# Score products of the forgetting-attention heads with 128 contraction rows instead of 68

### Which function is being tuned?

```python
def blocked_causal_attention(q, k, v, scale, decay=None):
    ...
        s = jnp.einsum("bhqd,bhkd->bhqk", q[:, :, q0:q1], k[:, :, :q1],
                       preferred_element_type=jnp.float32) * scale
        if decay is not None:
            s = s + decay[:, :, q0:q1, None] - decay[:, :, None, :q1]
...
        p = jax.nn.softmax(s, axis=-1)
        outs.append(jnp.einsum("bhqk,bhkd->bhqd", p.astype(v.dtype), v[:, :, :q1]))
```

### What was edited?

The two attention calls get their number of contraction rows from one table; FoX goes from 68 to 128. Rows 68 to 127 of `qT` and `kT` are filled with a second copy of the first 60 rows of the head. So that the score stays what it was, the first 60 of the 64 query rows are stored at 0.0625 instead of 0.125; the last four keep 0.125. The scale is now a per-partition operand of the activation that stores the queries. Each FoX pair has four more loads, of 60 rows each. The MLA call is as before.

```diff
-            k.act("activation", out=st_[:, 0:n], in_=C.bank[bk][:, 0:n], func=AF.Copy, scale=0.125, r=[("bank", bk)], w=[SG])
+            k.act("activation", out=st_[:, 0:n], in_=C.bank[bk][:, 0:n], func=AF.Copy, scale=C.qsc[:, 0:1], r=[("bank", bk), "qsc"], w=[SG])
...
                 jobs.append((x, 2, qT[s_][64:68, :, a:b], qx, ["QFx"], ("qT", (s_, x, 1))))
                 jobs.append((x, 3, kT[s_][64:68, :, a:b], kx, ["KFx"], ("kT", (s_, x, 1))))
+                jobs.append((x, 2, qT[s_][68:128, :, a:b], q3[0:60, :, a:b], ["QF"], ("qT", (s_, x, 2))))
+                jobs.append((x, 3, kT[s_][68:128, :, a:b], k3[0:60, :, a:b], ["KF"], ("kT", (s_, x, 2))))
...
-    ATT = [(None, None, C.Vf, 68, 1.0, 0), (None, None, C.Vm, 96, 96 ** -0.5, 512)]
+    ATT = [(None, None, C.Vf, 128, 1.0, 0), (None, None, C.Vm, 96, 96 ** -0.5, 512)]
...
+    c["c_qsc"] = np.where(np.arange(128) % 64 < 60, 0.0625, 0.125).astype(np.float32)[:, None]
```

More of the change, by code:

```diff
@@ L332, in setup @@
     C.c_padcol = k.dram_in("c_padcol", [128, 1])
+    C.c_qsc = k.dram_in("c_qsc", [128, 1])
     C.c_row = k.dram_in("c_row", [CR_N])
@@ L357, in setup @@
     C.padcol = k.sb("padcol", [128, 1], F32)
+    C.qsc = k.sb("qsc", [128, 1], F32)
     C.rowm = k.sb("rowm", [128, NT, NE], F32)
@@ L371, in setup @@
     k.dma(C.padcol[:], C.c_padcol, w=["padcol"])
+    k.dma(C.qsc[:], C.c_qsc, w=["qsc"])
     C.xidx = k.sb("xidx", [128, MT], I32)
```

### What did one profiled run look like?

The page is one execution under the profiler, slowest core; times in us unless marked ns, Lnnn a source line. Parts: engine busy times, 40 slices in busy tenths (PEclk is TensorE's granted clock), DMA queues, the critical chain, the costliest instruction groups (busy, mean ns, idle before and its releaser), DMA issues.

```text
span 6180.0 us, 123407 instructions; the slowest of 8 cores (6130.2 to 6180.0 us)
## 1 busy us (share of the span) xinstructions
PE 4978.1 (81%) x39164; PEld 2779.7 (45%) x39164; DVE 2053.7 (33%) x4088; ACT 3294.6 (53%) x3962; POOL 1410.5 (23%) x1464
## 2 busy tenths in 40 slices
PE   5798999998879995677467899999888799847730
PEld 3444555544434443455233455555444344435520
DVE  5542100111114655232683401111111165543258
ACT  4535777789982331223353377777999433212221
POOL 3330000000002433343451200000000134343458
PEclk8796555589999997889698855555999899978965
DMA  6544212233323545887873422221432344369978
GB/s 177 145 130 86 48 31 41 58 63 61 71 46 99 90 110 101 264 307 255 246 248 108 126 42 52 46 56 35 85 66 41 81 92 111 79 171 310 332 267 272
DMA packets 400570, 780.17 MB, mean 126 GB/s; under 512 B 205989, under 2 KB 276517, under 8 KB 375040
## 3 DMA queue, kind: packets, MB, share of 16 engines
q1 hardware_dynamic: 308640, 509.74, 29.1%
q0 software_dynamic: 91296, 262.54, 17.5%
HBM read 602.82 MB, written 330.06 MB: 151 GB/s over the span
## 4 chain that ended last, share of the span: by engine, by line
PE 67%; DMA 12%; DVE 9%; issue 7%; ACT 2%; POOL 1%; another core or an unknown queue 1%; SPq 1%; DVEq 0%; POOLq 0%; ACTq 0%
PE psall L207 67%; DVE lnx L207 3%; DMA out<-lnx 2%; DMA wm_top<-WB,widx 2%; DVE lst L207 1%; DMA wm<-WB 1%; ACT pb L207 1%; DMA orow<-OR 1%; DMA wm_top<-WB 1%; DMA yb<-YG,yidx 1%; POOL lmv L207 1%; DMA wkr<-w_in 0%; DMA kT<-KFx 0%; DVE zr L207 0%
## 5 line engine op out<-in xcount | busy, mean ns | idle before, releaser
L207 ACT ACTIVATE pb<-psall 128x1024 bf16<-128x1024 f32 (+1 forms) x2256 | 2188.9, 1069 | 463.2 <-PE psall L207 426.6
L207 PE MATMUL psall<-qT,kT 68*128 68x512 bf16 (+6 forms) x4896 | 1852.7, 478 | 43.2 <-DMA vv<-Vf 25.8
L207 PEld LDWEIGHTS psall<-vv,pb 128*128 128x128 bf16 x17952 | 1086.4, 117 | 1083.7 <-issue 1042.9
L207 PE MATMUL psall<-vv,pb 128*128 128x65 bf16 x17952 | 1225.2, 220 | 83.8 <-DVE pb L207 16.5
L207 DVE TENSOR_TENSOR pb<-pb,cmask 128x256 bf16<-128x256 bf16 (+1 forms) x656 | 150.3, 263 | 2228.8 <-ACT pb L207 2227.3
L207 ACT ACTIVATE sg<-psall 128x512 bf16<-128x512 f32 (+1 forms) x288 | 160.0, 561 | 625.4 <-PE psall L207 501.4
L207 PEld LDWEIGHTS psall<-qT,kT 68*128 68x128 bf16 (+1 forms) x4896 | 405.0, 117 | 81.8 <-issue 68.5
L207 DVE TENSOR_TENSOR tt<-psall,sg 128x512 f32<-128x512 f32 (+1 forms) x288 | 182.9, 643 | 444.8 <-PE psall L207 287.9
L207 POOL TENSOR_TENSOR mT<-tt,tt 128x512 bf16<-128x512 f32 (+1 forms) x144 | 184.0, 1278 | 623.4 <-DVE tt L207 537.3
L207 PE MATMUL psall<-xT,wm 128*128 128x256 bf16 x1536 | 211.1, 305 | 116.6 <-DVE xT L207 43.3
L207 POOL DMA_DIRECT2D wgm_top<-w_in x16 | 9.1, 570 | 1271.4 <-DVE zr L207 1271.4
(11 more groups left out here) (205 smaller groups left out, 6124.3 us busy)
## 6 DMA issues: line engine op xcount, KB each, us to landing
YG<-ys SPq DMA_DIRECT2D x96, 1024.0 KB
Hs<-lnx SPq DMA_DIRECT2D x132, 512.0 KB
lnx<-Hs SPq DMA_DIRECT2D x131, 512.0 KB
WB<-w_moe POOLq DMA_DIRECT2D x32, 1536.0 KB
wm_top<-WB SPq DMA_DIRECT2D x16, 1536.0 KB
wm<-WB SPq DMA_DIRECT2D x16, 1536.0 KB
lnx<-x SPq DMA_DIRECT2D x33, 512.0 KB
orow<-OR SPq DMA_DIRECT2D x66, 256.0 KB
```

What stands on the lines that cost most here:

```text
L207: ins = getattr(eng, o.meth)(*o.args, **kw)
```

### How fast was the old version?

| | |
|---|---|
| time, median of 3 runs | 6226.75 us (6186.5 to 6291.83) |
| the profiled execution's own time | 6181.5 us |
| its span, slowest core | 6180.0 us (cores 6130.2 to 6180.0) |
| busy share of the span | PE 81%, ACT 53%, PE weight load 45%, DVE 33%, POOL 23% |
| mean granted TensorE clock by core | 0.786 to 0.800 |
| ACT, exponent of 128x1024 (`pb<-psall`) | 2256, 2188.9 us busy |
| PE, score products (`psall<-qT,kT`) | 4896, 1852.7 us busy |
| PE, products with the values (`psall<-vv,pb`) | 17952, 1225.2 us busy |

### What was predicted before the run?

TensorE at clock 0.50 was taken to bound FoX, ScalarE to bound MLA; 416 us saved at MLA's pace, less 5 to 10 us a layer for loads, took 6227 to about 5820 us, 8 times in 10 between 5750 and 5920.

### Did it help?

The kernel now needs 6.0% less time.

| | before | after |
|---|---|---|
| time, median | 6259.29 us, 4 runs | 5864.83 us, 4 runs |
| ratio, undisturbed runs | | 0.9395, 95% interval 0.9262 to 0.9528 |
| profiled execution | 6181.5 us | 5827.87 us |
| granted TensorE clock, mean by core | 0.786 to 0.800 | 0.908 to 0.913 |

What follows compares the result with a forecast made beforehand.

Steps and rivals of the forecast that it cites:

- The main cause: FoX and MLA score products: the number of rows at work appears to set the clock, 0.50 over 68 rows, 0.98 over 96.
- TensorE sets the pace in FoX: FoX before the change: TensorE is the limit, busy 98.28 us in 100 at clock 0.50, ScalarE busy only 74.91 us.
- the neighbouring stage as the model: FoX at the pace of MLA: 762 us down to 554, saving about 208 us a layer, 416 us in both.
- The price at the start: First FoX pair of a layer: its added loads queue where DMA engines are full, costing 5 to 10 us a layer.
- The sum: Whole kernel: 416 us saved in both layers less the added loads leaves about 400 us, 6227 to 5827 us, said as 5820.
- something other than rows holds the clock down: Rival in FoX: clock stays at 0.50, only loads are added, about 6245 us; any result within 2% got 0.04.
- 128 rows on all cores draw the clock to some 0.8: Milder rival in FoX: the lower clock would keep back 50 to 80 us of the gain; no chance of its own given.

### Why was the prediction right?

**The main cause.** The number of contraction rows in the score products decides which clock TensorE is granted in attention. With 68 rows the forgetting-attention (FoX) stage ran at 0.50 (1.2 GHz) from end to end, with TensorE busy over 98 us in 100. With 128 rows TensorE's mean clock in the same stage is 0.98 to 1.00 by core (2.4 GHz), and the stage takes 566 to 576 us instead of 761 to 763 us in the first layer.

Four runs show that it is the rows and nothing that came with them. With the added rows filled with zeros, and nothing more loaded, the clock was 0.99. With the added loads but products over 68 rows it stayed at 0.50, and the time was 1.0028 of before (0.9940 to 1.0116). With 96 rows in FoX the clock was 0.98 and the stage took 564 us. With the latent-attention (MLA) products cut from 96 rows to 68, the change's opposite, that stage fell from 0.98 to 0.50 and went from 555 to 753 us on the same core.

**"TensorE sets the pace in FoX" held.** ScalarE waited for scores 247 times in 350 us of FoX before, and 20 times after. Behind the gain stands the next limit: ScalarE, with 105 exponents in 100 us and 95 us busy, so that FoX now goes at the pace of MLA and not at twice its old one. Taking the neighbouring stage as the model was what made the size right: a saving of 208 us a layer was forecast before costs, from 762 us down to MLA's 554. The two stages do run alike now. On one core FoX after the change, less its wait for loads at the start, takes 565.8 - 17.2 = 548.6 us, and MLA 549.4 us.

**The price at the start was right in kind and size.** The four added loads of a pair were forecast to delay the first pair of a layer by 5 to 10 us. The wait for that pair's second part grew from 8.2 to 17.2 us. The loads alone, with products over 68 rows, lengthened FoX on one core by 8.6 us in the first layer and 9.1 us in the second.

**The sum was a little too high.** About 400 us were forecast, 208 a layer less the price at the start. FoX gave 384 us on one core and 391 us on a core of the other die. The sum took all of FoX to the pace of MLA, but some 8 us of FoX before were its wait for the first pair's loads, which a faster TensorE doesn't shorten and which MLA doesn't have. Only the growth of that wait was taken off, not the 8 us themselves, 16 us in both layers. MLA's 554 us, which reach to the end of attention, are some 4 us longer than from its first to its last score products, and this gives back about half. The step is small beside the whole, and the mechanism stands.

**The rest is spread.** The spans of these two cores shrank by 355 and 414 us, since the stages outside attention took 33 us more on the one and 19 us less on the other. The change touches none of that work but the scale operand of the query projection; no run singled out the cause. But executions of the same kernel differ as much: before, on the chip of the experiments, core 5 took from 6171.7 to 6228.4 us in six executions with its mean clock at 0.795 to 0.798. So the ratio of 0.9395, against the forecast 0.935 (5820 / 6227), is as near as the measurement can tell.

**The two ways in which it might have failed.** That something other than rows holds the clock down is refuted by the runs above. That 128 rows on all cores draw the clock to some 0.8 did not come about in the profiled execution: between 600 and 1060 us, inside FoX, the eight cores have a mean clock of 0.98 to 1.00, and a dense stretch of 100 us behind attention has TensorE busy 94.80 to 97.61 us at 1.00 on all eight.

The Trainium skill, "TensorE: Matmul & The Clock Gate", section "What's actually happening", explains the two levels of the clock by how busy TensorE has been recently. In attention this case agrees with the two levels (0.50 and 1.00) and not with busy time as the only measure: the stage that was busy 98 us in 100 stayed at the lower level for 762 us, and the one busy 88 us has the upper. Going by that rule alone one would have expected no gain from more rows.

### What carries over to other kernels?

Look at the granted clock beside the busy share, stage by stage: a stage at 98% busy and clock 0.50 may need more rows in its products, not less work. If its products use only part of the rows, fill more of them; in this kernel zeros raised the clock as well as a copy did (0.99) and need no rescaling and no loads, but the zeroing should not stand ahead of what the stage needs first (here it held TensorE for 28 us). Forecast the gain from a stage that already has the upper clock, since the next engine's limit, not the doubled clock, decides what it is worth: here 762 us became 566 to 576 us. Take out first what the slow stage spends waiting for loads, since the clock doesn't shorten it.

### What did the runs show of the hardware?

- Between 68 and 96 rows the clock goes from 0.50 to 0.98, with the same steps, columns and products with the values around it. What happens in between wasn't tried. 96 and 128 are multiples of 32 and 68 isn't, and no run tells this apart from the mere number of rows.
- Rows of zeros count as rows at work: 0.99 with the 60 added rows at zero, 0.98 to 1.00 with data in them. The other 68 rows held data in both, so products of zeros alone weren't tried.
- The Trainium skill, "TensorE: Matmul & The Clock Gate", section "Architectural detail: the array is 16× 32×32, not 1× 128×128", has the array made of parts of 32 rows. By it, 68 and 96 rows both reach into the third part. They have different clocks here (0.50 and 0.98), so counting the parts that are touched would not have told them apart.
- The lower clock reaches beyond the product that has few rows: the products with the values, 128 rows before and after, took 1225.2 us busy before and 970.7 us after.
